# Gates by tanh of half the argument, inverse norms by GpSimd's power, in a hybrid decoder step with retrieved experts

### Which function is being tuned?

```python
def rmsnorm(x, g):
    xf = x.astype(jnp.float32)
    y = xf * lax.rsqrt(jnp.mean(xf * xf, axis=-1, keepdims=True) + EPS)
    return (y * g.astype(jnp.float32)).astype(x.dtype)

# decoder_layer
g_conv, g_swa, g_mem = jnp.split(jax.nn.sigmoid(gate_logits), N_BRANCH, axis=-1)
merged = g_conv * conv_y + g_swa * (swa_o @ w_swa_out) + g_mem * (mem_o @ w_mem_out)
x = x + merged @ w_out
x = x + peer_ffn(rmsnorm(x, norm2_g), peer_w_q, peer_keys, peer_w_down, peer_w_up)

# peer_ffn, per block of 128 tokens, 8 heads, 16 experts each
q = (xb @ w_q).reshape(PEER_BLOCK, PEER_HEADS, 2, PEER_DK_HALF)
s = jnp.einsum('thcd,hcnd->thcn', q, keys, preferred_element_type=jnp.float32)
...                                     # the 16 best experts of each head: eid, gate
u = w_down[eid]
act = jax.nn.gelu(jnp.einsum('td,thkd->thk', xb, u, preferred_element_type=jnp.float32), approximate=False)
return jnp.einsum('thk,thkd->td', (gate * act).astype(xb.dtype), w_up[eid])

y_prompt = rmsnorm(yp, final_norm_g)
y_sample = rmsnorm(ys, final_norm_g)
```

### Which lines change?

The gates' sigmoid becomes tanh of half the argument on ScalarE. VectorE adds 1 to it in the same instruction that multiplies by the branch, so the merged values are twice what they were, and the residual addition multiplies by 0.5. For the norms ScalarE's Square has the scale 1/32, so that its sum is the mean; GpSimd adds epsilon and raises to the power -0.5, in its own queue between the gathers, and neither ScalarE's root nor VectorE's reciprocal is left in these norms. Two estimates of the model that makes `plan` change too. The declarations of semaphores and of the column for -0.5 and the sample's norm at the end of the up side, changed like the others, are left out here.

```diff
@@ -27,6 +27,7 @@
 WIN = 128
 HD = 64
 SCALE = HD ** -0.5
+ROOT = 1.0 / 32
 MSCALE = 128 ** -0.5
 NEG = -1e30
 EPS = 1e-6
@@ -699,9 +701,7 @@
         st2 = small[:, 320:352]
         st3 = small[:, 352:400]
         hsum, hrec = st3[:, 0:8], st3[:, 8:16]
-        msq, mrec = st3[:, 16:17], st3[:, 17:18]
-        msq7, mrec7 = st3[:, 18:19], st3[:, 19:20]
-        msqs, mrecs = st3[:, 20:21], st3[:, 21:22]
+        msq, msq7, msqs = (st3[:, 16 + i:17 + i] for i in range(3))
         ssc = at(29696, 2, NKEYS)
 
         hot = at(40960, 2, 2, BATCH, P)
@@ -1065,7 +1066,7 @@
             if u < NU and u <= anorm_next + 1 and m.done("item", items.index(("as", u))) and \
                     (u < 2 or m.done("item", items.index(("at", u - 2)))):
                 m.put("amax", u)
-                m.end["aexp", u] = m.on_act(m.now, 4.8) - 1.3
+                m.end["aexp", u] = m.on_act(m.now, 2.6)
                 amax_next += 1
                 continue
             if anorm_next < amax_next and m.end["aexp", anorm_next] <= m.now:
@@ -1089,7 +1090,7 @@
                 continue
             if x1_next < NX and m.done("item", first_of_set(adds_x1[x1_next])):
                 m.put("x1", adds_x1[x1_next])
-                m.end["std", adds_x1[x1_next]] = m.on_act(m.now, 4.2) - 1.3
+                m.end["std", adds_x1[x1_next]] = m.on_act(m.now, 1.2) + 1.2
                 x1_next += 1
                 continue
             if sevac_next < NBATCH and m.done("scated", sevac_next):
@@ -1214,7 +1215,7 @@
 
             return NX + norms.index(s)
 
-        recs = [s for s in plan if s[0] in ("norm", "last")]
+        recs = [s for s in plan if s[0] in ("norm", "snorm", "last")]
 
         def rec_index(*s):
 
@@ -1325,7 +1326,7 @@
                 t = NT - 1
                 for x in plan:
                     if x == ("snorm",):
-                        sp.wait_ge(sy, 3)
+                        sp.wait_ge(sy, 2)
                         sp.dma_start(y_sample, ysm[0:NB, :]).then_inc(xsm_here, 16)
                     elif x == ("last",):
                         sp.wait_ge(l_ready, 1)
@@ -1339,6 +1340,8 @@
             @block.gpsimd
             def _(pool):
                 pool.memset(cmask, 0.0).then_inc(smask, 1)
+                pool.memset(minus_half, -0.5).then_inc(half_set, 1)
+                pool.wait_ge(half_set, 1)
                 pool.iota(iota128, [[1, P]], base=0, channel_multiplier=0,
                           allow_small_or_imprecise_dtypes=True).then_inc(iota_done, 1)
                 pool.memset(flip, 0.0).then_inc(tab_fill, 1)
@@ -1404,12 +1407,35 @@
                         pool.indirect_dma_start(dst, None, table, bass.IndirectOffsetOnAxis(
                             ap=idN[:, min(n, NT - 1) % 2, j:j + 1], axis=0)).then_inc(here, 16)
 
-                fetched = 0
+                def inverse_norm(s):
+
+                    if s[0] == "xnorm":
+                        u = s[1]
+                        v, squares_no = st2[0:tile_rows(u), u:u + 1], adds_x1.index(u) + 1
+                    else:
+                        v = {"norm": msq, "snorm": msqs[0:NB], "last": msq7}[s[0]]
+                        squares_no = norm_index(*{"norm": ("sum",) + s[1:], "snorm": ("ssum",), "last": s}[s[0]]) + 1
+                    pool.wait_ge(sq_done, squares_no)
+                    pool.tensor_scalar(v, v, EPS, None, ALU.add).then_inc(eps_added, 1)
+                    pool.wait_ge(eps_added, norms_made[0] + 1)
+                    pool.tensor_tensor(v, v, minus_half[0:v.shape[0]], ALU.pow).then_inc(rec_done, 1)
+                    norms_made[0] += 1
+
+                fetched, dots_before, norm_due, norms_made = 0, 0, None, [0]
                 for s in plan:
+                    if norm_due and s[0] not in ("dot", "up") and (s[0] in ("keys", "both", "xnorm", "norm", "snorm", "last", "xprep", "sdown", "sup")):
+                        inverse_norm(norm_due[0])
+                        norm_due = None
+                    if s[0] in ("xnorm", "norm", "snorm", "last"):
+                        norm_due = (s, dots_before)
                     if s[0] == "keys":
                         fetch_scores(s[1], s[2])
                     elif s[0] in ("dot", "up"):
+                        dots_before += 1
                         while fetched <= fetches.index(("row", row_index(s))):
+                            if norm_due and freed_by[fetches[fetched]] > norm_due[1]:
+                                inverse_norm(norm_due[0])
+                                norm_due = None
                             fetch(fetches[fetched])
                             fetched += 1
                     elif s[0] == "xprep":
@@ -1427,6 +1453,8 @@
                             pool.indirect_dma_start(rowS[b], None, w_up,
                                                     bass.IndirectOffsetOnAxis(ap=idcols[:, b:b + 1], axis=0))\
                                 .then_inc(rowS_here, 16)
+                if norm_due:
+                    inverse_norm(norm_due[0])
 
             @block.tensor
             def _(pe):
@@ -1818,14 +1846,16 @@
                     value = psum[:, bank[k] + 1, :]
                     sig = gsig[:, i % 2, :]
                     if br:
-                        dve.tensor_tensor(sig[:, 0:n], sig[:, 0:n], value[:, 0:n], ALU.mult).then_inc(taken, 1)
+                        dve.scalar_tensor_tensor(out=sig[:, 0:n], in0=sig[:, 0:n], scalar=1.0, in1=value[:, 0:n],
+                                                 op0=ALU.add, op1=ALU.mult).then_inc(taken, 1)
                         dve.wait_ge(taken, i + 1)
                         for out, first, tiles in merged_parts(m, br, g):
                             dve.tensor_tensor(out, out, columns(sig, first, tiles), ALU.add).then_inc(added, 1)
                     else:
                         parts = merged_parts(m, br, g)
                         for out, first, tiles in parts:
-                            ins = dve.tensor_tensor(out, columns(sig, first, tiles), columns(value, first, tiles), ALU.mult)\
+                            dve.scalar_tensor_tensor(out=out, in0=columns(sig, first, tiles), scalar=1.0,
+                                                     in1=columns(value, first, tiles), op0=ALU.add, op1=ALU.mult)\
                                 .then_inc(added, 1)
                         dve.wait_ge(added, adds[k])
                         dve.sem_inc(taken, 1)
@@ -1838,8 +1868,8 @@
                     x1 = xin(u)
                     dve.wait_ge(item_done, k + 1)
                     dve.wait_ge(x_here[u % 4], 16 * (u // 4 + 1))
-                    dve.tensor_tensor(x1, x1, psum[0:r, bank[k]:bank[k] + 2, :].rearrange("p b (k n) -> p (b k) n", n=P),
-                                      ALU.add).then_inc(x1_done, 1)
+                    dve.scalar_tensor_tensor(out=x1, in0=psum[0:r, bank[k]:bank[k] + 2, :].rearrange("p b (k n) -> p (b k) n", n=P),
+                                             scalar=0.5, in1=x1, op0=ALU.mult, op1=ALU.add).then_inc(x1_done, 1)
 
                 def residual_norm(u):
                     r = tile_rows(u)
@@ -1847,8 +1877,6 @@
                         dve.wait_ge(gains_here, 16)
                     if u == XS:
                         dve.wait_ge(xb_out[0], 16)
-                    dve.wait_ge(std_done, u + 1)
-                    dve.reciprocal(st2[0:r, u:u + 1], st2[0:r, u:u + 1]).then_inc(rec_done, 1)
                     dve.wait_ge(rec_done, u + 1)
                     dve.scalar_tensor_tensor(out=xb_of(u)[0:r].rearrange("p (k n) -> p k n", n=P), in0=xin(u),
                                              scalar=st2[0:r, u:u + 1],
@@ -2051,12 +2079,10 @@
                     dve.tensor_tensor(y, y, psum[:, 2 * (m % 2):2 * (m % 2) + 2, :], ALU.add).then_inc(y_sum, 1)
 
                 def norm_out(m):
-                    dve.wait_ge(std_done, norm_index("sum", m) + 1)
                     if m == 0:
                         dve.wait_ge(gf_here, 16)
-                    dve.reciprocal(mrec, msq).then_inc(rec_done, 1)
                     dve.wait_ge(rec_done, rec_index("norm", m))
-                    dve.scalar_tensor_tensor(out=y_at[m], in0=y_at[m], scalar=mrec, in1=gfb, op0=ALU.mult,
+                    dve.scalar_tensor_tensor(out=y_at[m], in0=y_at[m], scalar=msq, in1=gfb, op0=ALU.mult,
                                              op1=ALU.mult).then_inc(y_ready, 1)
 
                 gg = gate_s[0:R2]
@@ -2114,10 +2138,8 @@
                                              in1=acc if u else x1last, op0=ALU.mult, op1=ALU.add).then_inc(up_sum, 1)
 
                 def last_norm():
-                    dve.wait_ge(std_done, norm_index("last") + 1)
-                    dve.reciprocal(mrec7, msq7).then_inc(rec_done, 1)
                     dve.wait_ge(rec_done, rec_index("last"))
-                    dve.scalar_tensor_tensor(out=acc, in0=acc, scalar=mrec7, in1=gfb, op0=ALU.mult,
```

(26 more changed lines are left out.)

### What did one profiled run look like?

The page is one execution under the profiler, slowest core; times in us unless marked ns, Lnnn a source line. Parts: engine busy times, 40 slices in busy tenths (PEclk is TensorE's granted clock), DMA queues, the critical chain, the costliest instruction groups (busy, mean ns, idle before and its releaser), DMA issues.

```text
span 3337.3 us, 33150 instructions
## 1 busy us (share of the span) xinstructions
PE 3074.4 (92%) x11349; PEld 1813.6 (54%) x11349; DVE 2511.5 (75%) x5082; ACT 773.4 (23%) x2059; POOL 1617.6 (48%) x1269
## 2 busy tenths in 40 slices
PE   8999799988988997689999999999999999997977
PEld 5677688767746654354545545545544545543322
DVE  2298434887988799888999888988888867646455
ACT  2001541023411003332404304304303403400000
POOL 0000002554455676653556658657657747644443
PEclk9999899989998898899999999999999999998999
DMA  3111467989899999899999999999999999899998
GB/s 131 44 36 58 146 210 259 359 310 356 298 353 344 379 378 361 293 339 367 380 390 373 368 398 360 349 392 371 341 386 365 357 405 373 322 410 394 408 410 338
DMA packets 326170, 1077.16 MB, mean 323 GB/s; under 512 B 40467, under 2 KB 73876, under 8 KB 325339
## 3 DMA queue, kind: packets, MB, share of 16 engines
q0 software_dynamic: 172416, 625.03, 49.3%
q1 hardware_dynamic: 119275, 428.87, 34.3%
q10 hardware_dynamic: 34312, 21.16, 2.0%
HBM read 1052.50 MB, written 23.94 MB: 323 GB/s over the span
## 4 chain that ended last, share of the span: by engine, by line
PE 28%; DMA 23%; DVE 16%; issue 12%; POOL 8%; ACT 2%; ACTq 1%; SPq 0%; DVEq 0%; POOLq 0%
PE psum L1666 19%; DMA arena<-in_w_down,arena 12%; DMA arena<-in_w_up,arena 7%; POOL arena L1404 7%; DVE arena L2019 6%; PE psum L1469 4%; PE psum L1642 1%; DMA arena<-in_w_up 1%; ACTq L2264 1%; DVE arena L2113 1%; PE psum L1529 1%; DMA arena<-scratch_s 1%; DVE arena L2043 1%; PE psum L1513 1%; DMA arena<-in_cache_mv 1%
## 5 line engine op out<-in xcount | busy, mean ns | idle before, releaser
L1404 POOL DMA_INDIRECT arena<-in_w_down,arena x1024 | 1424.8, 1391 | 771.4 <-DVE arena L2019 544.2
L1666 PE MATMUL psum<-arena 128*128 128x512 f32 x3584 | 1602.5, 598 | 70.1 <-DMA arena<-in_w_up 66.4
L2019 DVE CUSTOM_DVE_ANT_0 arena<-arena 128x1024 f32<-128x1024 f32 x1024 | 1219.3, 1220 | 253.8 <-DMA arena<-in_w_down,arena 247.9
L1666 PEld LDWEIGHTS psum<-arena 128*128 128x128 f32 x3584 | 665.2, 192 | 864.5 <-issue 733.0
L1513 PE MATMUL psum<-arena 128*128 128x256 f32 (+2 forms) x1536 | 360.7, 389 | 22.3 <-DVEq L1831 13.0
L2321 ACT ACTIVATE arena<-arena 128x128 f32<-128x128 f32 x896 | 286.0, 391 | 343.1 <-DVE arena L2043 342.8
L2043 DVE TENSOR_TENSOR arena<-constants,arena 128x1024 f32<-128x1024 f32 x224 | 273.5, 1223 | 74.7 <-PE psum L1469 74.4
L1469 PEld LDWEIGHTS psum<-arena 128*128 128x128 f32 x1792 | 238.6, 196 | 164.9 <-ACT arena L2321 94.7
L1513 PEld LDWEIGHTS psum<-arena 128*128 128x128 f32 x1536 | 267.3, 194 | 104.6 <-DVEq L1831 16.2
L1469 PE MATMUL psum<-arena 128*128 128x128 f32 x1792 | 245.2, 281 | 54.5 <-ACT arena L2321 51.6
L2113 DVE SCALAR_TENSOR_TENSOR arena<-arena 128x1024 f32<-128x1024 f32 x128 | 164.3, 1284 | 134.9 <-DMA arena<-in_w_up,arena 134.3
(11 more groups left out here) (317 smaller groups left out, 2017.4 us busy)
## 6 DMA issues: line engine op xcount, KB each, us to landing
arena<-in_w_up SPq DMA_DIRECT2D x512, 512.0 KB, 6.9
arena<-in_w_gates SPq DMA_DIRECT2D x96, 768.0 KB, 6.3
arena<-in_w_o SPq DMA_DIRECT2D x40, 512.0 KB, 6.7
arena<-in_w_q SPq DMA_DIRECT2D x32, 512.0 KB, 5.8
arena<-in_w_down,arena POOLq DMA_INDIRECT x1024, 8.2
arena<-in_w_chunks SPq DMA_DIRECT2D x26, 512.0 KB, 3.5
arena<-scratch_s POOLq DMA_DIRECT2D x64, 128.0 KB, 6.0
scratch_s<-arena ACTq DMA_DIRECT2D x11, 512.0 KB, 7.7
```

The costliest lines, as they stand in the source:

```text
L1404: pool.indirect_dma_start(dst, None, table, bass.IndirectOffsetOnAxis(ap=idN[:, min(n, NT - 1) % 2, j:j + 1], axis=0)).then_inc(here, 16)
L1666: mm = pe.matmul(psum[:, 2 * (m % 2) + h, :], coef_block(m, s % NKEYS), wup[s % WUPR][:, h * 512:(h + 1) * 512], start=first, stop=end)
L2019: dve.tensor_tensor_reduce(row, row, rowD[slot_of["x", n]], 1.0, 0.0, ALU.mult, ALU.add, dots[:, n % 3, j:j + 1]).then_inc(row_used, 1)
```

### What were the times without the change?

| what | value |
|---|---|
| time, median of three runs | 3343.83 us |
| span of the profiled execution | 3337.3 us |
| TensorE matmuls busy | 3074.4 us (92%), 11349 instructions |
| VectorE busy | 2511.5 us (75%), 5082 |
| ScalarE busy | 773.4 us (23%), 2059 |
| GpSimd busy | 1617.6 us (48%), 1269 |
| moved by the DMA engines | 1077.16 MB, mean 323 GB/s |
| chain that ended last | PE 28%, DMA 23%, DVE 16%, issue 12%, POOL 8%, ACT 2% |

### What happened to the run time?

Run time went up by 1.4%.

The kernel after takes 3385.36 us, the median of four runs (3377.37 to 3389.40), against 3339.75 us for the kernel before (3326.26 to 3344.67, four runs): 45.6 us more, a ratio of 1.0145 with a 95% interval of 1.012 to 1.017.

A forecast was written before the change was run, and what follows sets the result against it. DMA engines were taken as nearly full (0.93 to 0.98), with TensorE filled by the dense pass from 1,600 us on. The sum was 3343.8 - 14 - 3 + 4, about 3331 us, range 3300 to 3352 us.

The forecast's parts named there:

- The order shifts, some 10 us either way.: VectorE's schedule is made with new estimates, so its order of work shifts, moving the time some 10 us either way.
- Norms through GpSimd cost VectorE 2 us each, 36 us in all, nearly all hidden, some 4 us stay.: Eighteen norms wait in GpSimd's queue behind a gather; VectorE's 36 us of waiting hides behind row waits, except some 4.
- Strongest way to the other side: GpSimd waits for the squares ahead of its gathers.: At eighteen norms GpSimd waits 2 to 3 us each, issuing no gather; the new order loses more; about 3365 us.
- A third of 43 us of TensorE's waits for the gates, 14 us, and 3 more.: Fewer ScalarE table loads cut TensorE's 43 us of gate-path waits by about 14 us; the exponent path gives 3 more.
- The DMA engines are nearly full, so rows arrive no faster.: Rows of the down table arrive no faster, as the DMA engines are at 0.93 to 0.98 of their time.

### Why was the prediction wrong?

The prediction was 3331 us, within 3300 to 3352, with a chance of 0.07 for slower by over 1%. Measured were 3385.4 us, 1.45% slower. The main cause is the new order of work: the two shortened estimates in the model that makes the kernel's list of work moved it, and the kernel after with the old estimates put back, and nothing else, took 3349.3 us, which is 36 of the 45.6 us. The same two estimates in the kernel before, with the old gates and norms, took 3363.1 us against 3339.0. Put on one after the other, by the medians: 3339.0 us before, 8.5 less with the gates by tanh, 16.1 more with the norms by GpSimd where they delay no free gather, 2.7 more with them early in GpSimd's queue, 36.1 more with the new order.

**"The order shifts, some 10 us either way."** This step failed, by a factor of 2.4 to 3.6: 24 us with the old norms and 36 us with the new. With the old gates and norms the loss has three parts. VectorE comes to many gate pairs one or two dot products earlier and waits longer for them: between the second and the fourth residual addition 27.6 us instead of 16.1, and by the same gate pair in both traces 12.7 us are lost there. In one place of that stretch, worth 7.2 us, GpSimd waited for ScalarE's last attention copy (11.4 us instead of 6.3) with gathers behind it in its queue, and VectorE's next dot product stood ahead of a selection of experts that could have filled the time, so that VectorE waited 17.0 us for one row instead of 5.4. After that, two more selections stood ahead of the sixth residual addition, and the stretch from the fourth to the sixth grew from 337.0 to 347.4 us; the next one gave 8.8 us back. The estimate of the exponentials alone made the kernel take 3353.7 us. With the new gates and norms, against the kernel after with the old estimates, the gate pairs of that stretch lose 6.3 us, the same place 4.0, and the next 8.0 us are lost around the first inverse norm behind it, where GpSimd stood for 10.4 us. Since the diff names these two estimates, the order could have been compared before forecasting.

**"Norms through GpSimd cost VectorE 2 us each, 36 us in all, nearly all hidden, some 4 us stay."** The waits came as forecast: VectorE waited 39.9 us for the power in the kernel after, and 33.7 us with the old order and the inverse norms in their best place, where it had waited 4.5 us for roots. What failed is "nearly all hidden". In that best place, gates included, the kernel took 3346.6 us, 16 more than with the gates alone (3330.4). Two parts of it show in the traces. At the end three norms run one after the other with nothing to hide them: from the last product of the up side (its end at 3322.2 us before, 3367.7 in the kernel after) to the end of the span it was 15.1 us and is 19.5, or 4.4 us more, the same 19.5 us as with the old order. Of these, 1.3 us are the chain itself, from the start of the squares to the start of the scaling: 1.71 us with root and reciprocal and 2.15 us with addition and power, three times. The other 3.1 us are GpSimd's drain, told below. The second part lies just behind the sixth addition: the same matmul comes at the same time in both kernels (0.2 us apart) at 1,303 us of the kernel before, and 14.1 us later with the norms on GpSimd at 1,383 us. In that stretch VectorE waits 12.6 us for the power, where ScalarE's root had cost no wait, and TensorE's waits for the coefficients that VectorE and ScalarE make for it grew from 16.6 to 25.7 us. The spans of the two profiled executions differ by only 7.1 us where the medians differ by 16, since that of the gates alone was one of its slowest (3337.8 us against a median of 3330.4).

**"Strongest way to the other side: GpSimd waits for the squares ahead of its gathers."** The mechanism was named, and its size was off: 2 to 3 us a norm were expected, and GpSimd stood 12.3, 10.4, 17.5 and 10.8 us at the first norm of the four pairs of tiles. It is the second cause. With each inverse norm behind the gathers that were free to go, and the new order kept, the kernel took 3362.1 us, 23 less than the 3385.4 of the kernel after. In the old order the same move changed 3349.3 to 3346.6, which these runs don't resolve. So the place in the queue costs much only with the new order, where the two norms of a pair are neighbours and five or six free gathers, instead of three or four, stand behind the first: the second inverse norm then waits behind them and VectorE waits up to 8.2 us for it; 23 us is thus no separate sum beside the order's 36, but mostly part of it. How these 23 us pass on is only partly seen: 12.3 us are there when the dense pass begins (1,510.3 against 1,498.0 us). By the same matmul in both traces 6 more are lost in the first 280 us of that pass, and 6 between 2,080 and 2,400 us, where the kernel with the late inverse norms catches up and the kernel after does not; why is not shown.

**"A third of 43 us of TensorE's waits for the gates, 14 us, and 3 more."** The direction was right. The gates alone, in the old order, bring 8.5 us by the medians, half of the 17; by the ratio they bring 12, with an interval of 5 to 18. The third was taken too large: these waits fell from 43.0 to 36.6 us, by 6.4 and not by 14. The table loads did go, from 82 to 33. The Trainium skill, "ScalarE: Activation LUTs", section "Table sets: the hidden batching unit", puts exp and tanh in one set, and sqrt and sigmoid in others; the trace agrees, with 29 loads at the gates before, 2 with tanh and the old norms, and none once the roots had gone. But the largest waits of TensorE for the gate path (19.1 and 13.0 us) stayed at 18.9 and 12.0. What released TensorE from them was VectorE's work at the gate pairs, not one of ScalarE's instructions.

**"The DMA engines are nearly full, so rows arrive no faster."** That they were nearly full was true, and it also meant that a pause in GpSimd's queue is hard to make up. The share fell from 0.93 to 0.87 between 900 and 1,100 us, and later there was little room to catch up: it was 0.98 between 1,600 and 2,000 us before and 0.97 after. From the first matmul of the dense pass to the end both kernels move 698 MB, at 376 GB/s in 1,856 us before and at 372 GB/s in 1,877 us after.

### What carries over to other kernels?

An operation put into the in-order queue that issues gathers is priced by what it waits for and by how far ahead of the consumer that queue runs, not by its own duration (0.57 to 1.4 us here); it belongs behind every transfer that is already free to go. That was worth 23 us with one order of work and 2.7 with another. The Trainium skill, "Perfetto Trace Analysis", section "Tensor Engine Instruction (MATMUL, LD_WEIGHTS)", says that GpSimd's execution is strictly first in, first out, and the six gathers that followed at once when a wait of 10.4 us ended agree. Where a model orders the work, a new estimate is a change of its own: time the new estimates with the old code, and the new code with the old estimates, since here the model's own end came 15 us earlier (2,908 instead of 2,922 us) while the chip took 24 us longer. To find where time is lost, follow the same instruction of an engine whose order did not change through both traces, here TensorE's matmuls.

### What did the hardware show that was not expected?

GpSimd's drain at the end of the block took 8.2 us, from the issue of the last power to 3,386.6 us, though the power itself took 0.57 us. Instructions at the line where the block ends, with durations in ns and start in us, in the kernel before:

```profile
L1229 POOLq DRAIN  x1: 13862/13862/13862, 3310.8 to 3310.8; - x1
...
L1229 SPq COMPARE_BRANCH  x1: 33/33/33, 3336.2 to 3336.2; - x1
```

After:

```profile
L1230 POOLq DRAIN  x1: 8215/8215/8215, 3378.4 to 3378.4; - x1
...
L1230 SPq COMPARE_BRANCH  x1: 33/33/33, 3383.0 to 3383.0; - x1
```

Before, it began among the last gathers and was over at 3,324.7 us, hidden under the last norms; the span ended 1.1 us after the last store had landed (3,336.2 to 3,337.3). After, the last instruction of GpSimd comes late, the drain begins behind it, and the span ends 4.2 us after the last store (3,383.0 to 3,387.2). The same 8.2 us stood in all four kernels with the norms on GpSimd. What the drain does in that time no run shows.

The power on a 128x1 column took 0.57 us at best and 1.41 us between gathers, 0.75 us on average, and the addition ahead of it 0.39 us, against 0.29 us for ScalarE's root and 0.16 us for VectorE's reciprocal: where no table load falls between, root and reciprocal are the faster pair.
